# Reloads of a spilled gate in a hybrid encoder layer: issued from ScalarE's queue instead of SyncE's

**Profiler page.** How to read it: one execution, slowest core, us unless ns; L and a number is a source line. 1 busy time by engine, 2 the same in 40 slices (tenths; PEclk the granted TensorE clock), 3 DMA queues, 4 the chain that set the end, 5 groups by cost and what they waited for, 6 DMA issues and landing times.

```text
span 1062.1 us, 14101 instructions; the slowest of 8 cores (1053.0 to 1062.1 us)
## 1 busy us (share of the span) xinstructions
PE 888.2 (84%) x4852; PEld 474.7 (45%) x4852; DVE 447.5 (42%) x686; ACT 435.4 (41%) x647; POOL 146.5 (14%) x181
## 2 busy tenths in 40 slices
PE   0715999898998993689899986999689994999996
PEld 0302455454544541345455543555345552555553
DVE  6553255563645532434522563225432265314323
ACT  0273545837466471646232541236222462214311
POOL 9010012130121210202100130001200021001100
PEclk9965999999999997889899997999889998999999
DMA  9557159899895999065525484245833557244342
GB/s 217 129 113 151 56 101 116 148 113 145 132 116 107 133 217 238 0 218 189 167 104 192 159 246 173 103 175 178 264 135 119 172 188 255 80 159 159 105 165 104
DMA packets 61940, 160.38 MB, mean 151 GB/s; under 512 B 4528, under 2 KB 40752, under 8 KB 51632
## 3 DMA queue, kind: packets, MB, share of 16 engines
q1 hardware_dynamic: 47024, 136.12, 41.2%
q0 software_dynamic: 14848, 23.37, 18.7%
HBM read 165.40 MB, written 34.22 MB: 188 GB/s over the span
## 4 chain that ended last, share of the span: by engine, by line
PE 72%; DMA 11%; ACT 6%; DVE 5%; SPq 3%; issue 3%; DVEq 0%; ACTq 0%; POOLq 0%
PE ps L462 20%; PE ps L445 19%; PE ps L294 12%; PE ps L353 8%; DMA mb<-gg_spill 8%; PE ps L373 5%; PE ps L281 3%; PE ps L328 3%; DMA r<-xT 3%; ACT hn L505 1%; SPq L1193 1%; ACT L479 1%; DVE ti L931 1%; DVE ti L819 1%; SPq L1206 1%
## 5 line engine op out<-in xcount | busy, mean ns | idle before, releaser
L462 PE MATMUL ps<-r 128*128 128x424 bf16 (+1 forms) x1280 | 238.2, 348 | 3.0 <-DVE r L1046 3.0
L445 PE MATMUL ps<-hn,r 128*128 128x424 bf16 (+1 forms) x1280 | 234.6, 343 | 0.1
L462 PEld LDWEIGHTS ps<-r 128*128 128x128 bf16 x1280 | 127.1, 100 | 112.5 <-issue 13.3
L445 PEld LDWEIGHTS ps<-hn,r 128*128 128x128 bf16 x1280 | 125.1, 98 | 104.8 <-issue 2.8
L294 PE MATMUL ps<-hn,r 128*128 128x424 bf16 (+2 forms) x704 | 121.9, 336 | 36.4 <-DVE hn L894 27.4
L746 ACT ACTIVATE r<-ps 128x424 f32<-128x424 f32 (+1 forms) x160 | 82.2, 521 | 131.2 <-PE ps L445 114.4
L1046 DVE TENSOR_TENSOR r<-r 128x424 bf16<-128x424 f32 (+1 forms) x120 | 79.9, 674 | 111.0 <-ACT r L746 110.9
L353 PE MATMUL ps<-r 128*128 128x424 bf16 (+2 forms) x620 | 114.4, 346 | 0.0
L1176 POOL TENSOR_TENSOR r<-r 128x424 bf16<-128x424 f32 (+1 forms) x40 | 42.7, 1068 | 513.8 <-ACT r L746 513.8
L294 PEld LDWEIGHTS ps<-hn,r 128*128 128x128 bf16 x704 | 65.7, 101 | 91.9 <-issue 42.9
L353 PEld LDWEIGHTS ps<-r 128*128 128x128 bf16 x620 | 60.8, 98 | 53.4 <-issue 2.0
(11 more groups left out here) (109 smaller groups left out, 845.6 us busy)
## 6 DMA issues: line engine op xcount, KB each, us to landing
r<-wup_b SPq DMA_DIRECT2D x40, 1024.0 KB, 6.5
r<-wdn_b SPq DMA_DIRECT2D x40, 1024.0 KB, 5.0
xall<-xT SPq DMA_DIRECT2D x6, 1696.0 KB, 22.1
wup_b<-w_up POOLq DMA_DIRECT2D x8, 1024.0 KB, 16.9
wdn_b<-w_dn POOLq DMA_DIRECT2D x8, 1024.0 KB, 19.4
xall<-xT SPq DMA_DIRECT2D x4, 1680.0 KB, 15.8
yT<-xall SPq DMA_DIRECT2D x3, 1696.0 KB, 10.7
r<-w_in_b SPq DMA_DIRECT2D x5, 768.0 KB, 15.1
```

The costliest lines, as they stand in the source:

```text
L445: ins = e.matmul(b[:, :n], lhsT=wu[U % 4][:, k, mi * 128:(mi + 1) * 128], rhs=hn[:, k, :n], start=(k == 0), stop=(k == 7))
L462: ins = e.matmul(b[:, :n], lhsT=wd[U % 3][:, k, :], rhs=hT[:, k, :n], start=(k == 0), stop=(k == 31))
```

**Old kernel.**

| what | value |
|---|---|
| time, median of 3 runs | 1063.29 us (1059.56 to 1063.48) |
| time of the profiled execution | 1063.64 us |
| its span on the slowest core (core 5) | 1062.1 us |
| spans of the eight cores | 1053.0 to 1062.1 us |
| mean granted TensorE clock of the cores | 0.932 to 0.939 |
| TensorE busy on core 5 | 888.2 us (84%) |
| VectorE, ScalarE, GpSimd busy | 447.5, 435.4, 146.5 us |
| packets of the hardware queue, share of the 16 DMA engines | 41.2%, 136.12 MB |
| packets of GpSimd's software queue | 18.7%, 23.37 MB |

**Computes.**

```python
def _layer(x, ...):
    hn = _rmsnorm(x, norm_mix)
    z = hn @ w_in                                   # 1024 -> 2048
    xr, gate, glu_v, glu_g = jnp.split(z, [512, 1024, 1536], axis=-1)
    xr_c, new_conv = _causal_dwconv(xr, conv_state, rnn_conv_w, rnn_conv_b)
    hr, new_h = _rglru(xr_c, h_state, ...)          # a, b from two gates; h = a*h + b
    y_rnn = hr * jax.nn.gelu(gate)
    v = glu_v * jax.nn.sigmoid(glu_g)
    vc, new_dw = _causal_dwconv(v, dw_state, dw_w, dw_b)
    y_conv = jax.nn.silu(_layernorm(vc, ln_conv_g, ln_conv_b))
    mix = jnp.concatenate([_rmsnorm(y_rnn, out_norm_rnn), _rmsnorm(y_conv, out_norm_conv)], axis=-1)
    x = x + mix @ w_out
    hm = _rmsnorm(x, norm_mlp)
    x = x + jnp.square(jax.nn.relu(hm @ w_up)) @ w_down
    return x, new_conv, new_h, new_dw
```

**Patch.** The function `load_gg` moves from SyncE's program to ScalarE's; its two waits and its transfer stay as they are. The first reload, which SyncE issued behind the first four blocks of the up weights, stands in ScalarE's program between the second and the third part of the last `dw_evac`. The other four, which SyncE issued behind the load of block g + 4 at g = 6, stand in ScalarE's program behind the relu of up tile 28.

```diff
@@ ScalarE's program
+            def load_gg(c):
+                c0, n = MCH[c]
+                e.wait_ge(d_sgg, 16 * (c + 1))
+                e.wait_ge(v_b, NP + c + 1)
+                e.dma_start(out=mb[:, :, :n], in_=gg_d[:, :, c0:c0 + n]).then_inc(d_lgg, 16)
+
...
                 dw_evac(i, 0)
                 sqrt_m(r)
                 for j in range(1, 4):
+                    if i == NM - 1 and j == 2:
+                        load_gg(0)
                     dw_evac(i, j)
...
                     if f == 26 and more:
                         sqrt_m(r)
+                    if f == 28 and more:
+                        load_gg(c + 1)
@@ SyncE's program
-            def load_gg(c):
-                c0, n = MCH[c]
-                e.wait_ge(d_sgg, 16 * (c + 1))
-                e.wait_ge(v_b, NP + c + 1)
-                e.dma_start(out=mb[:, :, :n], in_=gg_d[:, :, c0:c0 + n]).then_inc(d_lgg, 16)
-
...
             for U in range(4):
                 load_wu(U)
-            load_gg(0)
             e.wait_ge(p_dw, 4 * NM)
...
                             load_x(c + 1)
-                    if g == 6 and more:
-                        load_gg(c + 1)
                 for m in range(8):
                     load_wd(8 * c + m + 3)
```

**After the run.** Slower: a run takes 1.3% more time than it did.

The time went from 1063.25 us to 1076.87 us; the ratio is 1.0134 with a 95% interval of 1.0106 to 1.0162. The change made the kernel slower by 1.3%. The profiled execution after the change took 1076.14 us; its slowest core is core 3, with a span of 1074.6 us.

The account below looks back on a forecast made before the run. TensorE's waits for the reload, 17.1 us once and 44.0 us over four later chunks, were taken as the bound. Gains of 25.5 + 0.5 + 7 = 33 us off 1063.3 gave 1030, taken as 1032 us, range 1022 to 1047.

Parts of the forecast that it names:

- Where it acts: At y_rnn and its square, TensorE waits for the reload: 17.1 us once, 44.0 us over the four later chunks.
- The issue comes at the same moment and ScalarE is not hurt: ScalarE issues the reload at about the same moment as SyncE did, since the wait for gate_b stays; no size given.
- The landing at about 7.8 us: Later chunks: the reload lands 7.83 us after issue, like the least crowded one, at 633.9, so TensorE goes on at 638.
- the 25.5 us of the later chunks: Three later chunks: TensorE goes on about 8.5 us earlier in each, 25.5 us in all.
- The rival: Shared engines land the reload as late as before, ScalarE's hold delays relus about 1 us per chunk: 1067 us; no own chance.
- The first chunk: Output projection: reload lands at about 408 instead of 421.7, but yc at 422.9 limits the gain to 7 us, not 17.
- The sum: Whole kernel: gains of 25.5 + 0.5 + 7 = 33 us off 1063.3 give 1030, taken as 1032 us.
- the 0.5 us of the second reload: The later chunk whose reload already took 7.83 us gains 0.5 us.

**Why the prediction was wrong.**

The time went from 1063.25 to 1076.87 us where 1032 us had been forecast. The main cause: in a queue of its own the reload takes turns with SyncE's queue about packet for packet, its packets are 1.7 KB rows and those of the weights 8 KB rows, so it gets a fifth of the bytes (0.23 of 1.23 MB in 4 us of the fourth reload). So 1 MB weight blocks that SyncE issues after it, which one queue had kept behind it, now run beside it: of the two behind the fourth reload one landed 2 us before it, the other 0.6 us after. Its landings in the three crowded chunks (the third to fifth reload, which meet `x` and weights) went from 16.7, 17.9 and 16.7 us to 20.7, 21.3 and 20.7 us. TensorE's waits for it grew by 12.8 us on the slowest core, whose span grew by 12.5 us. With the later blocks held back until the reload had landed, and nothing else changed, the kernel took 1056.29 us; with packets of 6784 bytes for the reload and its spill, 1039.8 us; the kernel before, run beside these two, took 1061.45 us.

The steps, one by one:

- **Where it acts: right.** The prediction said that TensorE waits for the reload, 17.1 us once and 44.0 us over four chunks, and that the reload is queued behind weights and `x`. Both waits moved with the reload's landing in every kernel. Where the reload did land early, most of the waiting time came back as time: with large packets in the own queue the waits fell from 61.1 to 32.0 us, 29.1 us less (44.0 + 17.1 against 25.9 + 6.1), and the span of the slowest core from 1062.1 to 1037.1 us, 25.0 us less.
- **The issue comes at the same moment and ScalarE is not hurt: right.** The fourth reload was issued at 758.55 us, 0.1 us behind `gate_b` (756.57 + 1.92 us). With ScalarE making only the reload's two waits, and SyncE issuing it as before, the ratio was 0.9996.
- **The landing at about 7.8 us, and with it the 25.5 us of the later chunks: this step failed.** TensorE's wait in the four later chunks did not fall by 26 us, it grew by 11.5. The step took the duration of the one reload that meets an almost empty queue for the three that meet a chunk of `x` and two weight blocks, issued in the 3.7 to 4.6 us before them. "Shares the DMA engines" was taken to let it land as if it were nearly alone, without a row that shows how two queues share. The packets went turn by turn, so what had to be counted was the packet size on both sides: the profile's list of DMA issues gives 848 KB for the reload, and the code gives 128 x 4 rows of 1696 bytes, against 128 rows of 8192 bytes for a weight block. As an estimate from the one-for-one stretches, 512 packets of the reload can be accompanied by up to 512 weight packets, 4 MB, as much as the two blocks ahead and the two behind together. Even with large packets the crowded reloads took 11.5 to 11.8 us, not 7.8.
- **Only what is ahead of a transfer was counted, not what is behind it.** In one queue the reload was protected from the last up-weight block of the chunk and the first down-weight block. The prediction mentioned later landings of `x` or weights as something that a faster reload may cause, but not that the later weights would slow the reload itself. With these blocks held back the crowded reloads landed in 13.5 to 15.6 us.
- **The rival had part of the mechanism and too small a price.** It said that the engines may serve the large weight packets so that the reload lands as late as before, at 1067 us, all of that from ScalarE being held. The cost of the hold was nil and the landing was not as before but 3.4 to 4.1 us later, since the blocks behind came in as well. The chance of 0.03 for a slower kernel was too low: nothing in the rows read said how two queues share the engines.
- **The first chunk: this term failed too.** The prediction had the reload land at about 408 us, for which it gave no row, and let `yc` limit the gain to 7 us. With small packets there was no gain (landing 25.28 us against 23.71, wait 18.4 against 17.1). With large packets the reload landed after 12.93 us, TensorE's wait of 17.1 us fell to 6.1, and the output projection began at 419.56 us instead of 429.38. `yc` had landed at 419.2 us, 9.4 us after its issue at 409.77 us and not 14.0, so it did not hold TensorE, and the projection began 9.8 us earlier, not 7.
- **The sum.** By its own figures a later chunk gains 646.89 - 638, about 9 us and not 8.5; the 0.5 us of the second reload has no row. Neither matters beside the landing.

The Trainium skill, DMA: Bandwidth & Descriptors, section "Queues, rings and completion order", states that a DMA engine takes turns between the queues that have work, whole packets at a time. The trace agrees as far as turns by count go, where both queues are under way: 137 packets of one queue to 137 of the other, at 1.7 KB against mostly 8 KB; in the 4 us before that it was 84 to 314. The same page, section "Issuing engines are not separate DMA queues", says that issuing from several engines saves only the time of issuing. Here that was not the whole of it, and the measurement decides: the same transfer from another engine's queue changed the time by +1.3% with one packet size and by -1.8% (against the same layout in one queue) with another.

**What to carry to other kernels.**

Moving a transfer to another issuing engine does not take it out of the line. In this kernel it replaced "behind all that was issued before" by "about one packet for one packet with all that is issued before or after". Compare the bytes per packet (the contiguous row on both sides) of the urgent transfer with those of its neighbours: with rows of 6.8 KB beside 8 KB the own queue brought the reload forward, with rows five times smaller it fell behind even transfers issued later. Lay the urgent tensor out in long rows before giving it a queue (1039.8 us here), or hold the bulk loads back until it has landed (1056.29 us). The two together were not tried. Work out the landing in the crowded stage, not in the quiet one, and count what is issued behind the transfer as well as what is ahead.

**What the runs showed of the hardware that was not expected.**

An own queue starts late, and later when another is busy. The second reload, issued at 508.30 us, had its first packets after 510.5 us, 2.2 us later, although SyncE's queue moved nothing from 510 to 512 us. The crowded fourth reload, issued at 758.55 us, had none up to 762 us while 310 packets of `x` went through in the last 2 us of that; its first one came by 762.4, some 3.5 to 3.9 us after the issue. With large packets and an issue at 736.17 us the first 4 packets came between 739.5 and 740 us, 3.3 to 3.8 us after it.

Nor does an even share begin at once: 7.5 us after its issue the fourth reload had moved 84 packets of its 512, and with large packets the third reload, issued at 614.00 us, had moved 23 of its 128 by 620 us. In both `x` was moving in SyncE's queue. Whether packets of the other queue had already been taken in, or the new queue's packets were made later, was not tried and stays open. The slow start is of the same order of size in both layouts, so it does not decide between them, but it is part of why even the large packets did not land in 7.8 us.
